# The loop over late work moved from the end of the expert passes to their middle

## The chip, the cores and the metric

The kernel runs on one core of a Trainium2 chip. It is one launch, written by hand for five engines: TensorE (PE, with its weight loads as PEld), VectorE (DVE), ScalarE (ACT), GpSimd (POOL) and SyncE (SP), which issues the large DMAs. The metric is the device time of the launch in microseconds. The kernel before took 912.62 us, the median of three runs (910.6 to 913.16).

## What is computed

One layer of a hybrid model on 256 tokens (128 of a prompt, 128 of a sample), width 1024: a mixer with three branches, then a mixture of 64 experts of width 256 of which each token uses 8, and a shared expert. The change touches only the experts:

```python
scores = jax.nn.sigmoid(jnp.einsum('btd,de->bte', h, w_router))
_, idx = lax.top_k(scores + b_router, TOP_K)
...
gate = jnp.sum(jax.nn.one_hot(idx, N_EXPERTS) * wts[..., None], axis=-2)
hid = jax.nn.silu(jnp.einsum('btd,edf->btef', h, w_exp_gate)) * jnp.einsum('btd,edf->btef', h, w_exp_up)
routed = jnp.einsum('btef,efd->btd', hid * gate[..., None], w_exp_down)
...
x = _layer_norm(ALPHA * x + g2 * (routed + shared), ln2_g, ln2_b)
```

All weights are float32. An expert is 1 MB for the gate, 1 MB for the up and 1 MB for the down matrix; 64 experts are 192 MB.

## The kernel before

**Slots and sets.** After the router, the tokens of each expert are numbered. A job is 32 slots for tokens of one expert; four jobs make a set of 128 slots (`QUAD`). `SET_GROUPS` has 26 sets (`N_SETS`), and says how many of the four jobs belong to one expert: `[2, 1, 1]` is a set with three experts, `[4]` one with a single expert. Which expert stands where is decided on the chip by rank of its token count. So a set has one to three loads (62 in all, `N_LOADS`). A load is one expert's weights, two fetches of 1 MB into one of 5 up homes (`load_up`, L600) and one of 1 MB into one of 6 down homes (`load_down`, L605). Load n uses the home of load n - 5 (up) or n - 6 (down) after it: SP waits with `up_done` or `y_done` for the set of that load.

**Late items.** What does not fit into the fixed sets (experts with more tokens than slots, and the experts that got no place) is listed as late items, two items of 64 slots to a pass. The number of late passes is known only at run time, at least 1, at most 32. Every engine reads it (`late_set_count`) and runs a loop (`Fori`).

**The order.** A turn is two sets; PE's order is written by hand (L1806 to L1836). `gather` picks the tokens of two sets into `x_g` by matmuls with a 0/1 matrix (`pick`), in high and low parts, into the PSUM banks `y_bank`; ACT and DVE copy them out. `up` multiplies by gate and up weights into `gu_bank`; ACT applies SiLU (`silu`), DVE multiplies (`hidden`). `turn_hidden` transposes, ACT copies to `hid_t`. `down` multiplies by the down weights into `y_bank`; ACT takes the high part (`y_high`), DVE the low part (`y_low`). `scatter` adds both to the tokens' sums in four PSUM banks by matmuls with `put_back`. A turn on PE: up of the odd set, gather of the turn, scatter, down, transpose, up of the even set, scatter, down, transpose. The work of several sets is thus interleaved, so that the small waits for ACT and DVE are covered. `y_bank` is shared by gather and down, `x_g` by a turn.

**SP's order.** `ups(s)` and `downs(s - 1)` by turns, in one queue: an instruction that waits holds all that stand behind it. After the last set's loads comes the loop with two late loads per pass, behind `late_free`, which PE gives once the homes are free (after set 23's down product) and at the end of each pass.

**The end.** After the late loop and the last scatter, `moe_done` lets DVE and ACT do the residual and the layer norm, 17 us, and SP stores the result.

## Time and profile before

| | |
|---|---|
| median of three runs | 912.62 us |
| profiled execution | 913.47 us, span 911.7 us |
| PE busy | 789.9 us, 87% |
| DVE, ACT, POOL busy | 278.7, 143.7, 49.1 us |
| chain that ended last | PE 54%, DMA 28%, SP's queue 5% |
| the fetches of expert weights, issue to landing | 16.6 to 21.6 us (median of each kind) |
| mean rate of DMA | 307 GB/s |

The span is the time from the first to the last instruction in the profile; the launch is 1.8 us longer. In the page's part 2 each character is one fortieth of the span, 22.8 us. The mixer ends at about slice 17, the rest are the experts. Shares of the whole span hide that the two halves have different limits.

### The profile page before, as it was taken

Reading aid. Unit: us, or ns where it says so; the run is one execution under the profiler, and the core shown is the slowest. Engines: PE = TensorE matmul, PEld = TensorE weight load, DVE = VectorE, ACT = ScalarE, POOL = GpSimd, SP = SyncE. Lnnn points to the kernel's source line nnn. Section 1 sums busy time; section 2 is a strip of 40 time slices with the busy share of each in tenths; the row PEclk is TensorE's granted clock in tenths of the full one; section 3 lists DMA queues with packets and bytes.
Section 4 is the critical chain, followed back from the end, with each engine's and each line's share of the span. In section 5 each row is a group of like instructions: output and inputs, shape, how many; then the busy total and the mean of one; then the engine's idle time right before and its main releaser. Section 6 shows DMA issues by size and latency. Waiting matters only on the chain.

```text
span 911.7 us, 11041 instructions
## 1 busy us (share of the span) xinstructions
PE 789.9 (87%) x4278; PEld 420.4 (46%) x4278; DVE 278.7 (31%) x610; ACT 143.7 (16%) x255; POOL 49.1 (5%) x64
## 2 busy tenths in 40 slices
PE   1799999888999999599998989978998988979881
PEld 0478467444554445564444534332552542425440
DVE  2111463754532418431221212111221212112116
ACT  1121322111113011200111111010110111101101
POOL 0000022332010001200000000000000000000000
PEclk8689999999999999789999999988998989989996
DMA  8954433556677097598999999999999999999701
GB/s 285 388 151 170 154 123 112 183 191 243 234 242 262 13 376 291 222 393 331 422 421 421 420 421 421 421 422 415 422 419 422 421 421 421 419 422 412 294 0 46
DMA packets 68004, 279.55 MB, mean 307 GB/s; under 512 B 8913, under 2 KB 10961, under 8 KB 43121
## 3 DMA queue, kind: packets, MB, share of 16 engines
q1 hardware_dynamic: 63888, 270.10, 74.4%
q0 software_dynamic: 2144, 5.84, 2.0%
q10 hardware_dynamic: 1920, 2.92, 0.9%
q8 instruction: 34, 0.56, 0.2%
q14 instruction: 18, 0.14, 0.0%
HBM read 277.23 MB, written 1.61 MB: 306 GB/s over the span
## 4 chain that ended last, share of the span: by engine, by line
PE 54%; DMA 28%; SPq 5%; issue 5%; DVE 4%; ACT 2%; POOL 2%; PEldq 0%; DVEq 0%; ACTq 0%; PEld 0%; POOLq 0%
DMA up_homes<-in_w_exp_up 25%; PE bank L1724 16%; PE bank L1479 10%; PE bank L1472 6%; PE bank L1614 3%; PE bank L1598 3%; PE bank L1748 3%; DMA up_homes<-in_w_ada 2%; SPq L603 2%; PE bank L1702 2%; PE bank L1452 2%; PE bank L1759 1%; PE bank L1624 1%; PE bank L1495 1%; SPq L612 1%
## 5 line engine op out<-in xcount | busy, mean ns | idle before, releaser
L1724 PE MATMUL bank<-up_homes,x_g 128*32 128x512 f32 (+2 forms) x1360 | 210.0, 655 | 41.8 <-DMA up_homes<-in_w_exp_up 39.8
L1724 PEld LDWEIGHTS bank<-up_homes,x_g 128*32 128x32 f32 (+2 forms) x1360 | 66.0, 127 | 165.9 <-issue 164.7
L1479 PE MATMUL bank<-up_homes,down_homes 128*128 128x512 f32 x256 | 114.7, 603 | 1.7 <-issue 1.7
L1748 PE MATMUL bank<-down_homes,hid_t 128*32 128x512 f32 (+2 forms) x552 | 94.6, 596 | 0.7 <-ACT hid_t L931 0.7
L1479 PEld LDWEIGHTS bank<-up_homes,down_homes 128*128 128x128 f32 x256 | 48.9, 195 | 62.7 <-issue 62.7
L1346 DVE SCALAR_TENSOR_TENSOR hid<-silu_g,slot_gate,bank 128x256 f32<-128x256 f32 x27 | 13.0, 481 | 202.4 <-ACT silu_g L921 202.4
L1356 DVE TENSOR_TENSOR y_lo<-bank,y_hi 128x512 fp32r<-128x512 f32 x54 | 35.0, 687 | 113.6 <-ACT y_hi L916 113.6
L1472 PE MATMUL bank<-down_homes,up_homes 128*128 128x256 f32 x288 | 66.1, 392 | 2.5 <-DVE down_homes L1029 1.9
L1472 PEld LDWEIGHTS bank<-down_homes,up_homes 128*128 128x128 f32 x288 | 56.3, 197 | 11.3 <-issue 3.6
L1759 PE MATMUL bank<-y_hi,put_back 128*128 128x512 f32 x108 | 45.7, 423 | 3.8 <-DVE y_lo L1356 3.8
L1702 PE MATMUL bank<-pick,h_hi 128*128 128x256 f32 x224 | 48.3, 298 | 0.0
L1748 PEld LDWEIGHTS bank<-down_homes,hid_t 128*32 128x32 f32 (+2 forms) x552 | 26.1, 116 | 43.7 <-issue 43.5
L1702 PE MATMUL bank<-pick,h_lo 128*128 128x256 f32 x224 | 45.7, 286 | 0.0
L921 ACT ACTIVATE silu_g<-bank 128x256 f32<-128x256 f32 x27 | 10.4, 384 | 219.0 <-PE bank L1724 219.0
L1759 PE MATMUL bank<-y_lo,put_back 128*128 128x512 f32 x108 | 43.1, 399 | 0.0
L1748 PE MATMUL bank<-down_extra,hid_t 128*32 128x512 f32 (+2 forms) x128 | 39.9, 596 | 0.0
L1702 PEld LDWEIGHTS bank<-pick,h_hi 128*128 128x128 f32 x224 | 35.3, 195 | 0.5
L700 POOL TENSOR_TENSOR lev_k<-up_homes,lev_e 128x256 f32<-128x256 f32 x28 | 26.9, 981 | 158.4 <-ACT lev_e L846 158.4
L1702 PEld LDWEIGHTS bank<-pick,h_lo 128*128 128x128 f32 x224 | 35.4, 194 | 0.0
L931 ACT ACTIVATE hid_t<-bank 128x256 f32<-128x256 f32 x27 | 10.3, 383 | 157.2 <-PE bank L1735 157.2
L1329 DVE COPY x_g<-bank 128x512 f32<-128x512 f32 (+1 forms) x28 | 18.8, 673 | 50.7 <-PE bank L1702 50.7
L1452 PE MATMUL bank<-up_homes,lev_q 128*32 128x512 f32 x64 | 12.4, 915 | 23.7 <-DMA up_homes<-in_w_ada 23.7
(242 smaller groups left out, 749.0 us busy)
## 6 DMA issues: line engine op xcount, KB each, us to landing
up_homes<-in_w_exp_gate SPq DMA_DIRECT2D x64, 1024.0 KB, 16.6
up_homes<-in_w_exp_up SPq DMA_DIRECT2D x64, 1024.0 KB, 19.2
down_homes<-in_w_exp_down SPq DMA_DIRECT2D x53, 1024.0 KB, 21.6
up_homes<-in_w_in SPq DMA_DIRECT2D x13, 2048.0 KB, 10.4
up_homes<-in_w_ada SPq DMA_DIRECT2D x12, 2048.0 KB, 8.9
down_extra<-in_w_exp_down SPq DMA_DIRECT2D x11, 1024.0 KB, 20.2
up_homes<-in_w_out SPq DMA_DIRECT2D x2, 2048.0 KB, 10.9
up_homes<-mod_dram POOLq DMA_DIRECT2D x4, 512.0 KB, 6.3
```

What stands on the lines that cost most here:

```text
L700: nc.gpsimd.tensor_tensor(own(lev_k[:, at % 2]), own(kgate[:, d, :, tok(g)]), own(lev_e[:, at % 2]), ALU.mult).then_inc(k_ready, 1)
L1329: nc.vector.tensor_copy(x_g[:, 2 * p:2 * p + 2, 0:n], y_bank[1][:, :].rearrange("p (k s) -> p k s", k=2)[:, :, 0:n]).then_inc(x_dve_ready, 1)
L1356: nc.vector.tensor_tensor(y_lo[:, h, :], y_bank[h][:, :], y_hi[:, h, :].bitcast(F32), ALU.subtract).then_inc(y_lo_ready, 1)
L1452: ins = mm(out[i * COLS:i * COLS + rows, :], cond[:, k, :], w[:, k, :], start=k < COL_GROUPS, stop=k >= KD - COL_GROUPS, tile_position=(0, ...
L1472: ins = mm(halves[:, a], w[:, k, ct * P:(ct + 1) * P], h_t[:, k, :], start=k == 0, stop=k == KD - 1)
L1479: ins = mm(out[:, :], h_t[:, k, tok(h)], w[:, k, :], start=k == 0, stop=k == KD - 1)
L1598: ins = mm(out[:, :], left[:, k, tok(g)], right[:, k, cols], start=k == 0, stop=k == n_k - 1)
L1614: ins = mm(out[:, :], h_t[:, k, tok(g)], w[:, k, :], start=k == 0, stop=k == KD - 1)
L1702: ins = mm(y_bank[p % 2][:, u * SETS * QUAD:(u + 1) * SETS * QUAD], part[:, g, 2 * p + u, :], pick[:, g].rearrange("p i s -> p (i s)"), st ...
L1724: ins = mm(gu_bank[slots, :].rearrange("p (b n) -> p b n", b=2), x_g[:, k, st * QUAD + slots.start:st * QUAD + slots.stop], w[i][:, k], st ...
L1748: ins = mm(y_bank[h][slots, :], hid_t[:, f, slots], w[i][:, f * D + h * BANK:f * D + (h + 1) * BANK], start=f == 0, stop=f == 1, **where)
L1759: ins = mm(acc_bank[2 * g + h][:, :], put_back[:, st, g, :], y[:, h, :], start=False, stop=True, skip_group_check=True)
```

## The change

The late loop is taken from the end and put between turn 5 and the rest of turn 6 (`LATE_TURN` = 13 // 2 = 6, `LATE_SET` = 12). The two late loads get the places 29 and 30 in the row of homes, and all later loads move up by two places. Homes that the late loop used are given free by a new semaphore, `late_over`, at the loop's end. The loop has its own semaphores, which count from zero, so that the counts of the fixed sets don't depend on the number of passes. In turn 6, PE does no gather before the loop: it completes sets 10 and 11 with their scatters, runs the loop, and then gathers for sets 12 and 13. At the end of the sets, the up product of set 25 is put behind the down product of set 24 and ahead of its scatter. The diff, cut; the bodies of `late_pass` on ACT and DVE hold the same operations as the loop bodies that are removed.

```diff
+LATE_TURN = TURNS // 2
+LATE_SET = SETS * LATE_TURN
+LATE_LOAD = FIRST_LOAD[LATE_SET]
...
+def place_of(load):
+    return load + 2 * (load >= LATE_LOAD)
+def is_late(place):
+    return LATE_LOAD <= place < LATE_LOAD + 2
...
+def set_of(place):
+    return next(s for s in range(N_SETS) if place_of(FIRST_LOAD[s + 1] - 1) >= place)
+def fetches(home_of, place):
+    return sum(home_of(p) == home_of(place) and not is_late(p) for p in range(place + 1))
...
-            def ups(s):
-                for load in range(FIRST_LOAD[s], FIRST_LOAD[s + 1]):
-                    at = up_home(load)
-                    if load >= UP_HOMES:
-                        sp.wait_ge(up_done, set_of(load - UP_HOMES) + 1)
+            def ups(s, loads=None):
+                for load in loads or range(FIRST_LOAD[s], FIRST_LOAD[s + 1]):
+                    place = place_of(load)
+                    at = up_home(place)
+                    if is_late(place - UP_HOMES):
+                        sp.wait_ge(late_over, 1)
+                    elif place >= UP_HOMES:
+                        sp.wait_ge(up_done, set_of(place - UP_HOMES) + 1)
...
+                    place = place_of(load)
+                    at = down_home(place)
+                    if is_late(place - DOWN_HOMES):
+                        sp.wait_ge(late_over, 1)
+                    elif place >= DOWN_HOMES:
+                        sp.wait_ge(y_done, 2 * (set_of(place - DOWN_HOMES) + 1))
...
-            for s in range(2, N_SETS):
+            for s in range(2, LATE_SET):
                 ups(s)
                 if s > 2:
                     downs(s - 1)
-            downs(N_SETS - 1)
+            downs(LATE_SET - 1)
             more = late_set_count(sp)
             with sp.Fori(0, more) as t:
                 e = [sp.value_load(late_expert[0:1, bass.ds(t * 2 + i, 1)], min_val=0, max_val=N_EXP - 1) for i in range(2)]
                 sp.wait_ge(late_free, val(Count(t, 1, 1)))
                 for i in range(2):
-                    load_up(N_LOADS + i, e[i])
+                    load_up(LATE_LOAD + i, e[i], late_up_in[i])
                 for i in range(2):
-                    load_down(N_LOADS + i, e[i])
+                    load_down(LATE_LOAD + i, e[i], late_down_in[i])
+            for s in range(LATE_SET, N_SETS - 1):
+                ups(s)
+                if s > LATE_SET:
+                    downs(s - 1)
+            downs(N_SETS - 2)
+            ups(N_SETS - 1)
+            downs(N_SETS - 1)
...
             for j in range(1, TURNS):
-                if j > 1:
+                if j == LATE_TURN:
                     y_high(2 * j - 3)
-                silu(2 * j - 1)
-                gather_out(j)
-                turned_out(2 * j - 1)
-                y_high(2 * j - 2)
+                    silu(2 * j - 1)
+                    turned_out(2 * j - 1)
+                    y_high(2 * j - 2)
+                    y_high(2 * j - 1)
+                    act.wait_ge(hid_ready, LATE_SET)
+                    act.wait_ge(scattered, LATE_SET)
+                    more = late_set_count(act)
+                    with act.Fori(0, more) as t:
+                        late_pass(t)
+                    gather_out(j)
+                else:
+                    if j > 1 and j != LATE_TURN + 1:
+                        y_high(2 * j - 3)
+                    silu(2 * j - 1)
+                    gather_out(j)
+                    turned_out(2 * j - 1)
+                    y_high(2 * j - 2)
                 silu(2 * j)
                 turned_out(2 * j)
             y_high(N_SETS - 3)
+            y_high(N_SETS - 2)
             silu(N_SETS - 1)
             turned_out(N_SETS - 1)
-            y_high(N_SETS - 2)
             y_high(N_SETS - 1)
...
             for j in range(1, TURNS):
-                if j > 1:
+                if j == LATE_TURN:
                     y_low(2 * j - 3)
-                picks(j)
-                hidden(2 * j - 1, 1)
-                gather_out(j)
-                places(2 * j - 1, 1, 2 * j - 2)
-                slot_out(j, 2 * j)
-                y_low(2 * j - 2)
+                    hidden(2 * j - 1, 1)
+                    places(2 * j - 1, 1, 2 * j - 2)
+                    y_low(2 * j - 2)
+                    y_low(2 * j - 1)
+                    dve.wait_ge(gathered, 4 * LATE_TURN)
+                    dve.wait_ge(turned, LATE_SET)
+                    dve.wait_ge(hid_ready, LATE_SET)
+                    dve.wait_ge(put_back_ready, LATE_SET)
+                    dve.wait_ge(scattered, LATE_SET)
+                    more = late_set_count(dve)
+                    with dve.Fori(0, more) as t:
+                        late_pass(t)
+                    picks(j)
+                    gather_out(j)
+                    slot_out(j, 2 * j)
+                else:
+                    if j > 1 and j != LATE_TURN + 1:
+                        y_low(2 * j - 3)
+                    picks(j)
+                    hidden(2 * j - 1, 1)
+                    gather_out(j)
+                    places(2 * j - 1, 1, 2 * j - 2)
+                    slot_out(j, 2 * j)
+                    y_low(2 * j - 2)
                 hidden(2 * j, 0)
                 places(2 * j, 0, 2 * j - 1)
             y_low(N_SETS - 3)
+            y_low(N_SETS - 2)
             hidden(N_SETS - 1, 1)
             places(N_SETS - 1, 1, N_SETS - 2)
-            y_low(N_SETS - 2)
             y_low(N_SETS - 1)
...
+            def late_pass(t):
+                places = [LATE_LOAD, LATE_LOAD + 1]
+                pe.wait_ge(late_pick_ready, val(Count(t, 1, 1)))
+                for g in range(G):
+                    ins = mm(slot_sum[:, 1, :], pick[:, g, 0:JOBS, :].rearrange("p i s -> p (i s)").bitcast(F32), sel[:, g, 0, :],
+                             start=g == 0, stop=g == G - 1)
+                ins.then_inc(late_slot_summed, 1)
+                for p in range(4):
+                    if p >= 2:
+                        pe.wait_ge((late_x_act_ready, late_x_dve_ready)[p % 2], val(Count(t, 2, 1)))
+                    for ins in gather_tiles(p):
+                        pass
+                    ins.then_inc(late_gathered, 1)
+                pe.wait_ge(late_x_act_ready, val(Count(t, 2, 2)))
+                pe.wait_ge(late_x_dve_ready, val(Count(t, 2, 2)))
+                for arrives in late_up_in:
+                    pe.wait_ge(arrives, val(Count(t, 32, 32)))
+                for ins in up_tiles(0, [2, 2], places):
+                    pass
+                ins.then_inc(late_up_done, 1)
+                pe.wait_ge(late_hid_ready, val(Count(t, 1, 1)))
+                pe.wait_ge(late_slot_ready, val(Count(t, 1, 1)))
+                for f in range(2):
+                    ins = nc.tensor.transpose(turn_bank[:, f * QUAD:(f + 1) * QUAD], hid[:, f::2], ident)
+                ins.then_inc(late_turned, 1)
+                pe.wait_ge(late_hid_t_ready, val(Count(t, 1, 1)))
+                for arrives in late_down_in:
+                    pe.wait_ge(arrives, val(Count(t, 16, 16)))
+                for h in range(2):
+                    for ins in down_tiles(h, [2, 2], places):
+                        pass
+                    ins.then_inc(late_y_done, 1)
+                pe.wait_ge(late_put_back_ready, val(Count(t, 1, 1)))
+                pe.wait_ge(late_y_lo_ready, val(Count(t, 2, 2)))
+                for ins in scatter_tiles(1):
+                    pass
+                nc.tensor.drain().then_inc(late_free, 1)
...
             for j in range(1, TURNS):
-                up(2 * j - 1, 1, *loads_of(2 * j - 1), j)
-                gather(j, 2 * j - 1)
-                if j > 1:
+                up(2 * j - 1, 1, j)
+                if j != LATE_TURN:
+                    gather(j, 2 * j - 1)
+                if j > 1 and j != LATE_TURN + 1:
                     scatter(2 * j - 3, 1)
-                down(2 * j - 2, *loads_of(2 * j - 2), x_out(j + 1))
-                late_is_free(2 * j - 2)
-                turn_hidden(2 * j - 1, j + 1)
-                up(2 * j, 0, *loads_of(2 * j), j + 1)
-                scatter(2 * j - 2, 0)
-                down(2 * j - 1, *loads_of(2 * j - 1), y_out(2 * j - 2))
-                late_is_free(2 * j - 1)
+                down(2 * j - 2, y_out(2 * j - 3) if j == LATE_TURN else x_out(j + 1))
+                turn_hidden(2 * j - 1, j if j == LATE_TURN else j + 1)
+                if j == LATE_TURN:
+                    scatter(2 * j - 2, 0)
+                    down(2 * j - 1, y_out(2 * j - 2))
+                    scatter(2 * j - 1, 1)
+                    more = late_set_count(pe)
+                    with pe.Fori(0, more) as t:
+                        late_pass(t)
+                    nc.tensor.drain().then_inc(late_over, 1)
+                    gather(j, 2 * j)
+                    up(2 * j, 0, j + 1)
+                else:
+                    up(2 * j, 0, j + 1)
+                    scatter(2 * j - 2, 0)
+                    down(2 * j - 1, y_out(2 * j - 2))
                 turn_hidden(2 * j, j + 1)
-            up(N_SETS - 1, 1, *loads_of(N_SETS - 1), TURNS)
             scatter(N_SETS - 3, 1)
-            down(N_SETS - 2, *loads_of(N_SETS - 2), y_out(N_SETS - 3))
+            down(N_SETS - 2, y_out(N_SETS - 3))
+            up(N_SETS - 1, 1, TURNS)
+            scatter(N_SETS - 2, 0)
             turn_hidden(N_SETS - 1, TURNS)
-            scatter(N_SETS - 2, 0)
-            down(N_SETS - 1, *loads_of(N_SETS - 1), y_out(N_SETS - 2))
-            more = late_set_count(pe)
-            with pe.Fori(0, more) as t:
-                s = Count(t, 1, N_SETS)
-                turn = Count(t, 1, TURNS)
-                gather(turn, s, 1)
-                up(s, 0, *late_loads(Count(t, 1, 0)), turn + 1)
-                scatter(s - 1, 1)
-                turn_hidden(s, turn + 1)
-                down(s, *late_loads(Count(t, 1, 0)), x_out(turn + 1))
-                nc.tensor.drain().then_inc(late_free, 1)
-            scatter(N_SETS - 1 + Count(more, 1, 0), 1)
+            down(N_SETS - 1, y_out(N_SETS - 2))
+            scatter(N_SETS - 1, 1)
             nc.tensor.drain().then_inc(moe_done, 1)
```

**SP, around set 12.** Ahead of the rows of before stand the fetches for set 11's up and set 10's down product; the rows are the first of three loads for set 12, the first of two down loads of set 11, and the first load of set 13.

```order
L612 TENSOR_LOAD load_expert [waits up_done]
...
L603 DMA up_homes<-in_w_exp_gate 128x2048
L603 DMA up_homes<-in_w_exp_up 128x2048
...
L612 TENSOR_LOAD load_expert [waits y_done]
...
L607 DMA down_homes<-in_w_exp_down 128x2048
...
L612 TENSOR_LOAD load_expert [waits up_done]
```

Now (the first two rows are set 11's down loads, `late_free` starts the late ones, then set 12, then set 13 at `late_over`, and the third load of set 13 with the down loads of set 12 behind it):

```order
L638 TENSOR_LOAD load_expert [waits y_done]
...
L633 DMA down_homes<-in_w_exp_down 128x2048
...
L574 TENSOR_LOAD late_sets [waits table_ready]
...
L629 ISA [waits late_free]
L629 DMA up_homes<-in_w_exp_gate 128x2048
L629 DMA up_homes<-in_w_exp_up 128x2048
...
L633 DMA down_homes<-in_w_exp_down 128x2048
...
L638 TENSOR_LOAD load_expert [waits up_done]
...
L638 TENSOR_LOAD load_expert [waits late_over]
...
L638 TENSOR_LOAD load_expert [waits up_done]
...
L638 TENSOR_LOAD load_expert [waits y_done]
```

The down loads of set 11 have moved ahead of the loop, set 12's up loads behind it, and set 13's first two wait for the loop's end.

**PE, sets 11 to 13.** The first rows of before are up of 11, slot sums of the gather, scatter of 9, down of 10, transpose of 11, up of 12.

```order
L1724 MATMUL bank<-up_homes,x_g 32x512 [waits up_in1,x_dve_ready,up_in4,x_act_ready,hid_ready]
...
L1691 MATMUL bank<-sel,pick 128x5 [waits hid_t_ready,pick_ready]
...
L1759 MATMUL bank<-y_hi,put_back 128x512 [waits y_lo_ready,put_back_ready]
...
L1748 MATMUL bank<-down_extra,hid_t 32x512 [waits down_in3,down_in2,x_act_ready,down_in1,hid_t_ready]
...
L1735 MATMUL bank<-cst,hid 128x128 [waits slot_ready,hid_t_ready,hid_ready]
...
L1724 MATMUL bank<-up_homes,x_g 32x512 [waits up_in2,up_in3,x_dve_ready,up_in0,x_act_ready,hid_ready]
```

Now up of 11, scatter of 9, down of 10, transpose of 11, scatter of 10, down of 11, scatter of 11, then the count of late passes, slot sums and up of the late pass, and the slot sums of turn 6:

```order
L1808 MATMUL bank<-up_homes,x_g 32x512 [waits up_in1,x_dve_ready,up_in4,x_act_ready,hid_ready]
...
L1860 MATMUL bank<-y_hi,put_back 128x512 [waits y_lo_ready,put_back_ready]
...
L1838 MATMUL bank<-down_extra,hid_t 32x512 [waits down_in3,down_in2,y_lo_ready,down_in1,hid_t_ready]
...
L1830 MATMUL bank<-cst,hid 128x128 [waits slot_ready,hid_t_ready,hid_ready]
...
L1860 MATMUL bank<-y_hi,put_back 128x512 [waits y_lo_ready,put_back_ready]
...
L1838 MATMUL bank<-down_homes,hid_t 32x512 [waits down_in5,y_lo_ready,down_in4,hid_t_ready]
...
L1860 MATMUL bank<-y_hi,put_back 128x512 [waits y_lo_ready,put_back_ready]
...
L574 TENSOR_LOAD late_sets [waits table_ready]
...
L1875 MATMUL bank<-sel,pick 128x5 [waits late_pick_ready]
...
L1808 MATMUL bank<-up_homes,x_g 64x512 [waits late_up_in1,late_up_in0]
...
L1775 MATMUL bank<-sel,pick 128x5 [waits hid_t_ready,pick_ready]
```

The scatters of 10 and 11 have no other set's product in front of them any more, and the gather of turn 6 has moved behind the loop.

**PE, the end of the sets.** In before, transpose of 24, up of 25, scatter of 23, down of 24, transpose of 25, scatter of 24, down of 25, the loop:

```order
L1735 MATMUL bank2<-cst,hid 128x128 [waits slot_ready,hid_t_ready,hid_ready]
...
L1724 MATMUL bank1<-up_homes,x_g 128x512 [waits x_dve_ready,up_in0,x_act_ready,hid_ready]
L1724 MATMUL bank1<-up_homes,x_g 128x512 x7
L1759 MATMUL bank5<-y_hi,put_back 128x512 [waits y_lo_ready,put_back_ready]
...
L1748 MATMUL bank3<-down_homes,hid_t 64x512 [waits down_in1,y_lo_ready,down_in0,hid_t_ready]
...
L1735 MATMUL bank2<-cst,hid 128x128 [waits slot_ready,hid_t_ready,hid_ready]
L1735 MATMUL bank2<-cst,hid 128x128
L1759 MATMUL bank5<-y_hi,put_back 128x512 [waits y_lo_ready,put_back_ready]
...
L1748 MATMUL bank3<-down_homes,hid_t 128x512 [waits y_lo_ready,down_in2,hid_t_ready]
...
L548 TENSOR_LOAD late_sets [waits table_ready]
```

Now transpose of 24, scatter of 23, down of 24, up of 25, scatter of 24, transpose of 25, down of 25, scatter of 25, end:

```order
L1830 MATMUL bank2<-cst,hid 128x128 [waits slot_ready,hid_t_ready,hid_ready]
L1830 MATMUL bank2<-cst,hid 128x128
L1860 MATMUL bank5<-y_hi,put_back 128x512 [waits y_lo_ready,put_back_ready]
...
L1838 MATMUL bank3<-down_homes,hid_t 64x512 [waits down_in3,y_lo_ready,down_in2,hid_t_ready]
...
L1808 MATMUL bank1<-up_homes,x_g 128x512 [waits x_dve_ready,up_in4,x_act_ready,hid_ready]
L1808 MATMUL bank1<-up_homes,x_g 128x512 x7
L1860 MATMUL bank5<-y_hi,put_back 128x512 [waits y_lo_ready,put_back_ready]
...
L1830 MATMUL bank2<-cst,hid 128x128 [waits slot_ready,hid_t_ready,hid_ready]
...
L1838 MATMUL bank3<-down_homes,hid_t 128x512 [waits y_lo_ready,down_in4,hid_t_ready]
...
L1860 MATMUL bank5<-y_hi,put_back 128x512 [waits y_lo_ready,put_back_ready]
...
L312 UNCONDITIONAL_BRANCH
```

Set 25's up product has moved behind scatter and down, and nothing but the last scatter follows set 25.

## Rows read from the trace of the kernel before

**Rows 1.** The page, parts 2 and 5: forty slices; a group of instructions.
```profile
DMA  8954433556677097598999999999999999999701
GB/s 285 388 151 170 154 123 112 183 191 243 234 242 262 13 376 291 222 393 331 422 421 421 420 421 421 421 422 415 422 419 422 421 421 421 419 422 412 294 0 46
...
L1702 PE MATMUL bank<-pick,h_hi 128*128 128x256 f32 x224 | 48.3, 298 | 0.0
```

**Rows 2.** View by stretches (windows), columns named in its first line.
```profile
core 0: us, PE busy (x) PEld busy (x) DVE busy (x) ACT busy (x) POOL busy (x), PEclk, DMA share, GB/s
440.00:840.00 400.00, 360.17 (x2444) 168.07 (x2443) 79.28 (x199) 51.95 (x111) 0.00 (x0) 0.94 1.01 420
```

**Rows 3.** View of the waits, PE, 440 to 815 us.
```profile
PE bank L1724 <- DMA up_homes<-in_w_exp_up: 39.8, 12, 5.8
```

**Rows 4.** Chain of waits, 560 to 665 us: start, duration, what.
```profile
570.42 8.53 PE bank L1724 x64
...
583.24 25.70 DMA up_homes<-in_w_exp_up
...
609.07 9.67 PE bank L1724 x64
...
619.90 8.90 DMA up_homes<-in_w_exp_up
...
641.64 21.90 DMA up_homes<-in_w_exp_up
```

**Rows 5.** View by stretches: a restart, and the end of the stream.
```profile
425.00:427.00 2.00, 2.00 (x18) 2.00 (x19) 0.09 (x1) 0.60 (x1) 0.00 (x0) 1.00 0.39 115
...
842.00:848.00 6.00, 5.71 (x34) 2.27 (x27) 1.29 (x2) 1.36 (x3) 0.00 (x0) 1.00 0.70 262
```

**Rows 6.** Timeline of SP, DMA issues: start, duration, line, out<-in.
```profile
424.89 0.33 SPq L603 DMA_DIRECT2D up_homes<-in_w_exp_gate  x1
...
579.67 0.33 SPq L603 DMA_DIRECT2D up_homes<-in_w_exp_gate  x1
...
844.48 0.33 SPq L603 DMA_DIRECT2D up_homes<-in_w_exp_gate  x1
```

**Rows 7.** Chain of waits, 800 to 895 us.
```profile
787.03 24.62 DMA up_homes<-in_w_exp_up
...
811.78 8.97 PE bank L1724 x64
...
821.74 4.02 PE bank L1702 x32
...
840.65 3.57 PE bank L1748 x32
...
844.99 6.87 PE bank L1724 x16
...
857.29 0.46 PE bank L1735 x2
...
860.11 3.62 PE bank L1759 x8
...
867.83 0.55 DVE y_lo L1356
...
870.12 0.91 PE bank L1691 x4
...
877.03 7.09 PE bank L1724 x32
884.12 2.05 PE bank L1759 x8
...
887.05 3.67 PE bank L1748 x16
```

**Rows 8.** Timeline of PE: start, duration, line, out<-in, [idle before].
```profile
592.35 0.83 PE L1691 MATMUL bank<-sel,pick 128*128 128x5 f32 x6
...
886.00 0.39 PE L1735 MATMUL bank<-cst,hid 128*128 128x128 f32 x2
...
892.12 0.50 PE L1759 MATMUL bank<-y_hi,put_back 128*128 128x512 f32 x1 [1.41 <-DVE y_lo L1356]
```

More of the change, by code:

```diff
@@ L635, in downs @@
                         sp.wait_ge(h_lo_ready, G)
-                    load_down(load, expert_of(load))
+                    load_down(place, expert_of(load))
             ups(0)
@@ L1736, in turn_hidden, with down_tiles, down, scatter_tiles @@
                 ins.then_inc(turned, 1)
-            def down(s, groups, loads, times, free):
-                pe.wait_ge(hid_t_ready, val(s + 1))
-                for load, count in zip(loads, times):
-                    pe.wait_ge(down_in[down_home(load)], val(16 * count(DOWN_HOMES)))
-                w = [down_home_at[down_home(load)] for load in loads]
+            def down_tiles(h, groups, places):
+                w = [down_home_at[down_home(place)] for place in places]
+                for f in range(2):
+                    for i, slots, where in pieces(groups):
+                        yield mm(y_bank[h][slots, :], hid_t[:, f, slots],
+                                 w[i][:, f * D + h * BANK:f * D + (h + 1) * BANK], start=f == 0, stop=f == 1, **where)
+            def down(s, free):
+                places = [place_of(load) for load in range(FIRST_LOAD[s], FIRST_LOAD[s + 1])]
+                pe.wait_ge(hid_t_ready, s + 1)
+                for place in places:
+                    pe.wait_ge(down_in[down_home(place)], 16 * fetches(down_home, place))
                 for h in range(2):
                     need(*free[h])
-                    for f in range(2):
-                        for i, slots, where in pieces(groups):
-                            ins = mm(y_bank[h][slots, :], hid_t[:, f, slots],
-                                     w[i][:, f * D + h * BANK:f * D + (h + 1) * BANK], start=f == 0, stop=f == 1, **where)
+                    for ins in down_tiles(h, SET_GROUPS[s], places):
+                        pass
                     ins.then_inc(y_done, 1)
-            def scatter(s, st):
-                pe.wait_ge(put_back_ready, val(s + 1))
-                pe.wait_ge(y_lo_ready, val(2 * s + 2))
+                if s == set_of(LATE_LOAD + 1 - UP_HOMES):
+                    nc.tensor.drain().then_inc(late_free, 1)
+            def scatter_tiles(st):
                 for g in range(G):
@@ L1758, in scatter @@
                         for y in (y_hi, y_lo):
-                            ins = mm(acc_bank[2 * g + h][:, :], put_back[:, st, g, :], y[:, h, :], start=False, stop=True, skip_group_check=True)
-                ins.then_inc(scattered, 1)
+                            yield mm(acc_bank[2 * g + h][:, :], put_back[:, st, g, :], y[:, h, :], start=False, stop=True, skip_group_check=True)
+            def scatter(s, st):
+                pe.wait_ge(put_back_ready, s + 1)
+                pe.wait_ge(y_lo_ready, 2 * s + 2)
+                for ins in scatter_tiles(st):
+                    pass
+                ins.then_inc(scattered, 1)
```

167 lines of the change are left out of this document (92 added, 75 removed).

## The prediction

> **What bounds the kernel now.** I read the page's forty slices first: from slice 20 to slice 36, about 433 to 843 us, the DMA engines move 412 to 422 GB/s in every slice but the tensor engine still has gaps [rows 1]. The view by stretches says it in one row: over 440 to 840 us DMA share 1.01 and 420 GB/s, PE busy 360 of 400 us [rows 2]. The waits confirm which end is late: PE stood 39.8 us in 12 stops in front of the up product, all for the fetch of expert weights [rows 3]. So the end of the weight stream, and what TensorE still has to do behind it, set the time; PE work that fits into those stops is free. A stretch in which the DMA engines have nothing to fetch is not, for the stream never catches up.
>
> One fetch below is 1 MB (the page's 1024 KB): an expert has two for the up product and one for the down product. Between the landing of set 12 (583.24 + 25.70 = 608.9) and of set 15 (641.64 + 21.90 = 663.5) the queue holds 22 fetches: 54.6 / 22 = 2.48 us each; I use 2.49, which is 1.049 MB at 421 GB/s [rows 4].
>
> **The late pass before.** It runs once (the gather has 224 = 14 x 16 matmuls per part: 13 turns and one pass [rows 1]). Its six fetches are issued from 844.48, when set 23's down product has ended, and the stream has just run dry: over 842 to 848 the share is 0.70, so 0.30 x 6 = 1.8 us are lost [rows 5, 6]. A restart costs: the first issue at 424.89 is followed by a share of 0.39 over 425 to 427, so full flow begins in effect at 425 + 0.61 x 2 = 426.2, 1.3 us after the issue [rows 5, 6]. With it the regular stream ended at 844.48 + 1.3 - 1.8 = 844.0; call that E. After the fetches PE is the bound: it works without a stop for weights from 811.78 on [rows 7].
>
> **Part 1: the late fetches go ahead of 14 sets' weights.** 6 x 2.49 = 14.9 us of stream that lay behind E now lie before it. E moves by +14.9. Nothing hides this.
>
> **Part 2: the stream runs dry in the middle.** This is the cost that the diff doesn't tell at once. All times on before's clock, up to set 11 nothing is changed.
> (a) Set 12's fetches no longer go out at 579.67; the late ones wait for set 10's down product. When the queue ends: a landing shows up 2.5 us after the mean end of its bytes (set 23: 811.64, and 14 fetches behind it, 34.9 us, would end at 846.5 instead of 844.0) [rows 4, 6, 7]. Set 12's six would end at 608.9 - 2.5; without them, and with the two of set 11's down product still in the queue, it is dry at 606.4 - 14.9 + 5.0 = 596.5. PE: set 11's up product ends at 592.4 (the gather began there), the gather is gone, scatter 2.0, down 3.6: 598.0; issue +0.3 (844.22 to 844.48), flow +1.3: 599.6 [rows 5 to 8]. Dry 3.1 us.
> (b) Then 12 fetches go through (late 6, set 12's 6, whose homes are free): 29.9 us, to 629.5. The next, set 13's, need the two late homes and wait for late_over. The chain to it, with the same pieces as at the end of before: y_hi and y_lo of set 10, 2.8 (857.29 to 860.11); scatter at the lower clock as there 3.6; down of set 11, 3.6; wait for y_lo 1.4 (890.7 to 892.12); scatter 2.1: 611.6. Count and picks 1.6 (868.5 to 870.12): 613.2. Late pass from slot sums to end of up product, 870.12 to 884.12, 14.0: 627.2. SiLU, product, transpose 1.2, copy 1.0 (886.00 to 887.05), down 3.7, wait 1.4, scatter 2.1: 636.6 [rows 7, 8]. Drain 0.2, SP's issue behind a wait 0.7 (578.95 to 579.67), flow 1.3: 638.8 [rows 4 to 6]. Dry 9.3 us.
> (c) Set 13's third up fetch waits for set 12's up product, and the down fetches of set 12 queue on SP behind it. The two that may go carry 4 x 2.49 = 10.0, to 648.8. PE from 636.8: slot sums, gather and copy 6.9 as in the late pass (870.12 to 877.03), up 7.1: 650.8, then 0.7 + 1.3: 652.8 [rows 7]. Dry 4.0 us. From there 12 fetches are free to go and the old rhythm holds: the homes are shifted by two, the distance in loads (5 and 6) is the same.
> Sum 3.1 + 9.3 + 4.0 = 16.4 us. No row shows this stretch, so from both sides: the scatter and the two gathers at the full clock (2.1 instead of 3.6; 821.74 has 4.0 for the gather, so 5.9 instead of 6.9) take 3.5 off; an up product that starts after a stop took 8.97 to 9.67 instead of 7.1 [rows 4, 7], and such a start for the late one and for set 12's, with one more slow scatter, adds up to 6.6. So 13 to 23.
>
> **Part 3: what is saved at the end.** Set 23's up product starts 32.2 us before E in both (811.78 and 844.0), because the last 14 fetches behind it are the same. Before, it is 82.4 us from there to the end of the last scatter (892.12 + 2.05: 894.2). After: to the end of set 24's transpose 33.2 (844.99). Set 25's up product no longer stands there, so set 23's scatter must wait for its y_lo: it starts 2.8 after the transpose in front of it (844.5), as 860.11 does after 857.29, at 847.3, and is slow as that one is: 3.6, ends 851.0. Down of 24, 3.6: 854.6. Up of 25, 6.9: 861.5; that it stands ahead of set 24's scatter hides the y_lo of 24 (without it 2.8 us and a slow scatter), and the scatter (2.1) hides SiLU and product of 25: 863.6. Transpose and copy 1.1, down 3.6, wait 1.4, scatter 2.1: 871.8 [rows 7, 8]. Saved 894.2 - 871.8 = 22.4 us. Set 25's weights land about E, ten us before they are wanted. If the clock stays up, 1.5 more; if the up product starts low, 2 less: 20.4 to 23.9.
> The number of instructions of PE, DVE and ACT is the same, and so are the bytes. The new semaphores take the place of old ones, wait for wait.
>
> **Sum.** +14.9 + 16.4 - 22.4 = +8.9 us. The profiled execution took 913.5 us (span 911.7), so 922.4; that is 0.9 above the median of the three runs, 912.6, and from there the sum is 921.5, which I take. With both ends of parts 2 and 3 together: 912.6 + 14.9 + 12.9 - 23.9 = 916.5 to 912.6 + 14.9 + 23.0 - 20.4 = 930.1.
>
> **Rivals.**
> 1. Faster: the middle never runs dry, or PE's stops soak it up. The change pays for itself only below 22.4 - 14.9 = 7.5 us of dry stream. If the late loop is as short as the DMA queue is long (29.9 us after 599.6, against 39.2 by my chain) and restarts cost nothing, the result is 912.6 - 7.5 = 905. For it: 39.8 us of PE stops look like room [rows 3], and half of my dry time is in (b), a chain of eight small waits. Against: the share of 1.01 leaves the stream no way to catch up [rows 2], and (b) is measured, piece by piece, within 2 us.
> 2. Nearly even: the dry spells are half as long (8 us), 913. Speaks for it: two of the three spells end with a restart of 1.3 us that I lay on top. Against: (b) alone is 9.3.
> 3. Worse: entering and leaving the loop stops the engines. Between DVE's last y_lo (868.4) and the late slot sums (870.12) lie 1.7 us, count, branch and picks together, but with the DMA engines idle [rows 1, 7]. In the middle any fetch of code meets a full weight queue. No row shows its price there; from below it is nothing, from above the 8.9 us of the weight fetch that landed soonest in the chain (619.90) [rows 4]. I take nothing, and 8.9 us at one jump on the chain of (b) gives 930.4.
> The Trainium skill, Runtime: NRT & Kernel Launch, section on instruction fetch, states that a taken branch to a page that isn't loaded forces a DMA fetch before execution goes on. By that rule (b) grows by a fetch at the loop's entry, and one at its end; the 1.7 us above leave no room for a slow one with free DMA engines, so the trace doesn't bear it out there, and with a full queue no run here shows it.
>
> **Chances.** Forecast 0.71; rival 3 (a cost at the jumps in the middle, 924 to 932) 0.12; rival 2 0.07; rival 1 0.10. Slower by over 0.3% (2.7 us, about what a measurement of this kernel tells from no change) 0.83, within 0.07, faster 0.10. The range, 914.5 to 929, leaves out rival 1, half of rival 2 and some 0.06 at the top.
>
> **What would show it.** In the profile after: three dips in the DMA row near 597, 630 and 650 us, together some 16 us, the middle one longest; one SP wait of about 30 us on late_over; no late gather behind set 25; the regular stream's end near 875 (844.0 + 14.9 + 16.4); up of 23 near 842 and from there 60 us to the end of the last scatter. I am wrong if the dips sum to under 8 us, if the stretch from up of 23 to the last scatter isn't 20 us shorter than 82.4, or if PE stops at the loop for more than 3 us with nothing that waits.

## The result, and the profile after

The changed kernel took 917.87 us (median of seven runs, 916.97 to 919.69), the kernel before 913.07 in the same series: ratio 1.0072, interval 1.0057 to 1.0087. It is slower, by 0.7% by this ratio; the two medians lie 4.8 us apart.

The page of the changed kernel, whose profiled execution took 917.87 us, answers to [rows 1]:

```profile
DMA  8963524556775197598999999995999999999911
GB/s 281 388 190 131 184 93 153 183 183 223 269 248 214 46 379 307 195 423 332 422 421 421 419 421 421 397 381 225 368 422 421 421 421 422 421 420 420 419 60 46
```

Slices 26 to 29 now fall to 397, 381, 225 and 368 GB/s; at the end slice 38, which carried 294 GB/s, carries 419, and only 39 and 40 are nearly empty (60 and 46). The view by stretches (columns as in [rows 2], share and GB/s last) has the three gaps between full flow:

```profile
590.00:602.00 12.00, 9.33 (x53) 5.03 (x50) 2.12 (x4) 1.75 (x4) 0.00 (x0) 0.86 0.72 294
...
626.00:647.00 21.00, 16.53 (x118) 9.83 (x122) 4.69 (x13) 2.96 (x6) 0.00 (x0) 1.00 0.53 196
647.00:655.00 8.00, 2.33 (x22) 0.69 (x14) 1.50 (x5) 0.77 (x2) 0.00 (x0) 0.89 0.77 291
655.00:870.00 215.00, 190.31 (x1274) 88.23 (x1278) 40.73 (x103) 26.77 (x57) 0.00 (x0) 0.93 1.01 421
870.00:880.00 10.00, 7.62 (x52) 3.29 (x46) 1.38 (x3) 1.36 (x3) 0.00 (x0) 1.00 0.36 151
```

By share the gaps cost 12 x 0.28 + 21 x 0.47 + 8 x 0.23 = 15.1 us; with the small gains of rounding between them taken off, single microseconds add up to 3.4, 9.7 and 1.8, together 14.9. By bytes against 421 GB/s it is more: 3.6 + 11.2 + 2.5 = 17.3 us. (GB/s: what the DMA engines moved in the stretch; 421 is full flow.) The last row puts the end of the stream at 870 + 0.36 x 10 = 873.6 us.

SP's wait for the end of the loop (columns: us in all, times, longest), forecast as about 30 us:

```profile
SPq L638 <- PEq L1956: 29.5, 1, 29.5
```

The chain of waits through the middle (start, duration, what), which answers to the pieces that the prediction took from [rows 7]:

```profile
592.38 3.57 PE bank L1838 x32
...
599.09 3.42 PE bank L1860 x8
602.51 3.62 PE bank L1838 x32
...
607.62 2.10 PE bank L1860 x8
...
611.80 0.65 PE bank L1875 x4
612.46 5.40 PE bank L1792 x32
...
618.68 7.10 PE bank L1808 x32
...
627.93 3.67 PE bank L1838 x16
...
633.09 2.08 PE bank L1860 x8
...
635.78 1.03 PE bank L1775 x8
636.80 4.01 PE bank L1792 x32
...
641.75 7.11 PE bank L1808 x64
...
650.02 6.96 DMA up_homes<-in_w_exp_up
```

Down of 10, scatter of 10 (3.4 us at the lower clock: granted 0.57 from 599.0 to 602.5), down of 11, scatter of 11, slot sums, gather and up of the late pass, its down product and scatter, then the slot sums, gather and up product of the next turn, and the fetch that had to wait for it. From the end of set 10's down product (595.95) to that of set 12's up product (648.86) it is 52.9 us; the prediction had 598.0 to 650.8, 52.8.

The end, from set 23's up product:

```profile
841.17 8.62 PE bank L1808 x64
...
876.09 2.08 PE bank L1860 x8
878.16 3.58 PE bank L1838 x16
881.75 7.07 PE bank L1808 x16
888.81 1.85 PE bank L1860 x8
...
891.36 3.71 PE bank L1838 x8
```

Set 23's up product, scatter of 23, down of 24 and up of 25, scatter of 24, down of 25: against [rows 7] the late pass is gone, and set 25's up product stands behind set 24's down product. PE's waits for weights over 440 to 850 us are what they were (39.8 us in 12 stops in [rows 3]):

```profile
PE bank L1808 <- DMA up_homes<-in_w_exp_up: 40.3, 11, 6.7
```

**A mark that is free of the start.** The first 400 us, which the change doesn't touch, differ from run to run by nearly as much as what is at stake: the first up product began between 395.8 and 401.1 us in the twelve profiles of this study, one of each kernel. So I compare the stretch from its start to the end of the last scatter; what follows took 17.3 to 17.5 us in all. Its ends, changed kernel (start, duration, line, operation):

```profile
398.70 1.51 PE L1808 MATMUL bank<-up_homes,x_g 128*64 128x512 f32 x6 [1.09 <-DVE x_g L1377]
...
898.26 0.40 PE L1860 MATMUL bank<-y_lo,put_back 128*128 128x512 f32 x1
```

and the kernel before:

```profile
400.80 1.51 PE L1724 MATMUL bank<-up_homes,x_g 128*64 128x512 f32 x6 [1.09 <-DVE x_g L1329]
...
893.84 0.39 PE L1759 MATMUL bank<-y_lo,put_back 128*128 128x512 f32 x1
```

898.66 - 398.70 = 499.96 us against 894.23 - 400.80 = 493.43: +6.5 us, the 0.7% of the ratio. (The two profiled executions differ by 4.4 because in the changed one the first up product started 2.1 us earlier.)

Even this stretch keeps some chance at its end. In the ten kernels with the new order of the last sets, set 23's scatter stands behind the same pause of 2.38 us. It took 2.08 us in five of them and 3.5 to 3.7 us in the other five, though TensorE's code is the same there in all ten. So the table below also has the time from the first up product to the start of set 23's up product, which lies ahead of it, and the scatter itself.

### The profile page after: what moved, and what is told of

Same layout as the page of the kernel before. It is cut to its first block, busy times and chain, and to the rows that moved or that the text cites. A ratio compares the mean times of both kernels' runs of the same rounds, so it can differ in the third digit from the quotient of the medians.

```text
span 916.1 us, 11033 instructions
## 1 busy us (share of the span) xinstructions
PE 784.6 (86%) x4278; PEld 417.2 (46%) x4278; DVE 278.5 (30%) x610; ACT 144.2 (16%) x255; POOL 49.2 (5%) x64
## 4 chain that ended last, share of the span: by engine, by line
PE 57%; DMA 26%; issue 5%; DVE 4%; SPq 3%; ACT 2%; POOL 2%; PEldq 1%; DVEq 0%; PEld 0%; ACTq 0%; POOLq 0%
DMA up_homes<-in_w_exp_up 23%; PE bank L1808 16%; PE bank L1563 10%; PE bank L1556 6%; PE bank L1838 4%; DMA up_homes<-in_w_ada 3%; PE bank L1698 3%; PE bank L1682 3%; PE bank L1860 2%; PE bank L1792 2%; PE bank L1536 2%; SPq L629 2%; PE bank L1708 1%; PE bank L1579 1%; POOL lev_k L739 1%
## 5 line engine op out<-in xcount | busy, mean ns | idle before, releaser
L1808 PE MATMUL bank<-up_homes,x_g 128*32 128x512 f32 (+2 forms) x1360 | 206.4, 643 | 43.2 <-DMA up_homes<-in_w_exp_up 40.3
L1556 PEld LDWEIGHTS bank<-down_homes,up_homes 128*128 128x128 f32 x288 | 56.0, 196 | 11.2 <-issue 3.4
L1377 DVE COPY x_g<-bank 128x512 f32<-128x512 f32 x26 | 18.0, 692 | 47.9 <-PE bank L1792 47.9
```

The source lines that it names most:

```text
L1556: ins = mm(halves[:, a], w[:, k, ct * P:(ct + 1) * P], h_t[:, k, :], start=k == 0, stop=k == KD - 1)
L1808: yield mm(gu_bank[slots, :].rearrange("p (b n) -> p b n", b=2), x_g[:, k, st * QUAD + slots.start:st * QUAD + slots.stop], w[i][:, k], st ...
```

## Experiments

Theory 1: the weight stream sets the time. The loop puts six fetches ahead of the rest and, through waits for homes, lets the stream run dry; the end of the sets gets shorter. "Stretch" is the mark above, "to up 23" the part of it up to the start of set 23's up product, "scatter" the scatter behind the pause of 2.38 us at the end (set 24's in the old order, set 23's in the new), "lost" the loss in bytes against 421 GB/s. The ratios come from all runs of a kernel (4 to 12 each, 7 to 21 of the kernel before), the other columns from its one profile; where they disagree, what the other runs did isn't shown.

| kernel | ratio to before, interval | stretch us | to up 23 | scatter | lost us |
|---|---|---|---|---|---|
| before | 1 | 493.4 | 411.0 | 3.62 | none in the middle |
| changed | 1.0072 (1.0057 to 1.0087) | 500.0 | 442.5 | 2.08 | 17.3 |
| e1_no_fetch | 1.0051 (1.0032 to 1.0070) | 499.9 | 442.5 | 2.08 | 30.3 |
| e2_old_end | 1.0081 (1.0062 to 1.0100) | 500.7 | 442.5 | 3.60 | 17.2 |
| e3_downs_first | 0.9988 (0.9974 to 1.0003) | 492.8 | 435.1 | 2.08 | 9.8 |
| e4_combo | 0.9955 (0.9940 to 0.9970) | 490.3 | 431.1 | 3.63 | 6.9 |
| e5_release | 1.0054 (1.0036 to 1.0072) | 500.0 | 442.5 | 2.08 | 17.0 |
| e6_end_only | 0.9977 (0.9962 to 0.9992) | 492.6 | 410.9 | 2.08 | none in the middle |
| e7_turn9 | 1.0061 (1.0040 to 1.0083) | 500.5 | 441.3 | 3.59 | 16.5 |
| e8_best | 0.9918 (0.9894 to 0.9942) | 490.5 | 431.0 | 3.46 | 6.1 |
| e9_short_chain | 0.9926 (0.9899 to 0.9952) | 490.4 | 430.9 | 3.47 | 6.2 |
| e10_short_after | 1.0075 (1.0046 to 1.0103) | 503.7 | 443.5 | 3.65 | 18.2 |

**Are the late bytes the cost, or the point that they can't pass?** e1_no_fetch (the two down fetches are shortened likewise):

```diff
-                    load_up(LATE_LOAD + i, e[i], late_up_in[i])
+                    at = up_home(LATE_LOAD + i)
+                    for b, w in enumerate((w_exp_gate, w_exp_up)):
+                        sp.dma_start(up_homes[:, at, b * PIECE:b * PIECE + DE], ...[:, 0:DE]).then_inc(late_up_in[i], 16)
...
```

> The changed kernel, but the late pass fetches only an eighth of each of its six weight blocks (0.75 MB instead of 6 MB) and computes with what the homes hold besides; so its output is not the reference's. Theory 1 (the stream is held by the chain of small waits in the middle: set 13's third fetch can't go before set 12's up product has ended, and the number of fetches ahead of that point doesn't matter): the dry spells grow from 14.9 us by 13.1 us (seven eighths of six fetches of 2.49) and the time stays, 917.9 within 1.5 us. Theory 2 (the dry spells are harmless, the late bytes ahead of the other weights are the cost): 13 us less, 905.

```profile
590.00:604.00 14.00, 11.33 (x70) 5.51 (x66) 2.13 (x4) 1.75 (x4) 0.00 (x0) 0.88 0.68 246
616.00:647.00 31.00, 25.50 (x163) 14.65 (x165) 6.57 (x21) 3.54 (x7) 0.00 (x0) 0.99 0.34 135
647.00:656.00 9.00, 3.07 (x26) 0.95 (x18) 1.50 (x5) 0.77 (x2) 0.00 (x0) 0.88 0.68 261
```

The stretch is 499.9, the same to a tenth, with 5.25 MB less to fetch; the loss in bytes went from 17.3 to 30.3, by 13.0 where 13.1 were forecast. Its median is 916.1, 4.3 us above the kernel before in its own series, where the changed kernel lay 4.8 above. So in the changed kernel the late bytes are free and the dry stream isn't a cost beside them: both are one wait, from the point where the queue runs out to set 12's up product.

**Fill the gap.** e3_downs_first, on SP:

```diff
+            ups(LATE_SET)
+            downs(LATE_SET)
+            ups(LATE_SET + 1)
+            for s in range(LATE_SET + 2, N_SETS - 1):
                 ups(s)
-                if s > LATE_SET:
-                    downs(s - 1)
+                downs(s - 1)
```

> The changed kernel with one change on SP: the three down fetches of set 12 stand ahead of set 13's up fetches instead of behind them. Theory 1: they fill 7.5 of the 9.7 us of the middle dry spell, the rest stays: 917.9 - 7.5 = 910.4, already below the kernel before (913.1). Rival (TensorE's chain through the loop is what the middle costs, the stream catches up): no change, 917.9.

```profile
588.00:600.00 12.00, 9.33 (x53) 4.96 (x50) 2.12 (x4) 1.75 (x4) 0.00 (x0) 0.85 0.74 294
632.00:640.00 8.00, 6.46 (x50) 5.71 (x52) 1.75 (x5) 1.19 (x2) 0.00 (x0) 1.00 0.72 245
640.00:653.00 13.00, 7.38 (x66) 2.52 (x58) 1.83 (x7) 0.77 (x2) 0.00 (x0) 0.93 0.83 330
```

7.2 us less than the changed kernel in the stretch (500.0 to 492.8), 7.5 less lost, 7.5 forecast. TensorE's order is the same in both, so this is the stream's share and not TensorE's chain. Against the kernel before it is no difference that the runs can tell.

**Let the two homes go earlier.** e5_release changes what SP waits for (in `downs` likewise, the last late down product):

```diff
-                        sp.wait_ge(late_over, 1)
+                        sp.wait_ge(late_up_done, late_count[0])
```

> The changed kernel, with one change: set 13's first two up fetches wait for the last late up product and no longer for the end of the loop (its down fetches for the last late down product). The order on SP is that of the changed kernel. Theory 1: the middle dry spell shrinks from 9.7 us to under 1, but the two blocks' ten us are then through earlier and the spell in front of set 13's third fetch grows by as much, since it waits for set 12's up product, whose place is set by TensorE's chain: no change in time, ratio to before 1.007. Rival (each dry spell is a cost of its own): 9 us less, ratio 0.997.

```profile
590.00:602.00 12.00, 9.34 (x53) 5.10 (x50) 2.12 (x4) 1.75 (x4) 0.00 (x0) 0.86 0.74 294
635.00:655.00 20.00, 12.65 (x107) 7.52 (x106) 3.57 (x12) 1.96 (x4) 0.00 (x0) 0.95 0.36 140
```

The middle gap and the third have become one of the same size (20 us at a share of 0.36), the stretch is 500.0 again. A fetch that comes sooner is worth nothing if the next in SP's queue can't.

**Both, and more blocks ahead.** e4_combo has e5's waits and this order:

```diff
+            ups(LATE_SET)
+            downs(LATE_SET)
+            ups(LATE_SET + 1, [first, first + 1])
+            downs(LATE_SET + 1)
+            ups(LATE_SET + 1, [first + 2])
+            ups(LATE_SET + 2)
...
```

> The changed kernel with these changes on SP: down fetches of set 12 ahead of set 13's up fetches; set 13's first two up fetches wait for the last late up product, not for the end of the loop; set 13's down fetches (which wait for the last late down product) stand ahead of its third up fetch. Theory 1: 22 fetches instead of 16 fit between the late fetches' start and the end of set 12's up product, so only the first dry spell (3.4 us) is left of 14.9: 917.9 - 11.5 = 906.4, 0.7% below the kernel before. Rival (TensorE's chain): 917.9. If the limit is somewhere in between, the profile shows a dry spell near 650 us.

```profile
590.00:602.00 12.00, 9.33 (x56) 4.82 (x49) 2.13 (x4) 1.75 (x4) 0.00 (x0) 0.87 0.72 292
602.00:665.00 63.00, 43.60 (x275) 23.22 (x277) 10.03 (x31) 5.88 (x12) 0.00 (x0) 0.89 1.01 422
665.00:675.00 10.00, 10.00 (x88) 6.19 (x84) 2.18 (x5) 1.58 (x3) 0.00 (x0) 1.00 0.72 285
```

The gaps near 630 and 650 are gone. I had forecast 11.5 us: set 23's up product starts 11.4 us earlier than in the changed kernel, and the loss in bytes is 10.4 less. The stretch fell by 9.7 only, to 490.3, because 1.7 us went back behind that start, most of it in the scatter (start, duration; 8.62 and 2.08 in the changed kernel):

```profile
830.14 8.77 PE bank L1819 x64
...
865.17 3.63 PE bank L1871 x8
```

A new gap stands at 667 us, 3.2 us by bytes. There every block that has a home is fetched, and the next waits for set 13's up product. e8_best asks whether that is a limit of its own; PE gives `late_up_free` after set 10's up product:

```diff
-                sp.wait_ge(late_free, val(Count(t, 1, 1)))
+                sp.wait_ge(late_up_free, val(Count(t, 1, 1)))
                 for i in range(2):
                     load_up(LATE_LOAD + i, e[i], late_up_in[i])
+                sp.wait_ge(late_free, val(Count(t, 1, 1)))
...
```

> e4_combo, and the late up blocks are fetched when set 10's up product has ended, 19 us before its down product. The first dry spell (3.3 us in e4_combo) goes. Theory 1a (homes and chain are the limit: e4_combo has a new dry spell of 2.8 us at 667 us, in front of set 13's up product's end, where all 28 blocks that have a home are through): what is gained in front comes back there, ratio as e4_combo, 0.9955. Theory 1b (the stream alone): 3.3 us less, 0.992.

```profile
590.00:602.00 12.00, 9.33 (x71) 3.89 (x64) 2.13 (x4) 1.75 (x4) 0.00 (x0) 0.96 1.02 423
648.00:656.00 8.00, 3.71 (x34) 1.25 (x26) 1.50 (x5) 0.77 (x2) 0.00 (x0) 0.97 0.79 314
666.00:676.00 10.00, 10.00 (x92) 6.26 (x88) 2.01 (x4) 1.58 (x3) 0.00 (x0) 1.00 0.64 251
```

The first gap is gone, but there is one near 651 us now (2.0 us by bytes), and the one at 667 has grown from 3.2 to 4.0: 6.1 us lost instead of 6.9, stretch 490.5 instead of 490.3, set 23's up product at 431.0 instead of 431.1. So in the profiles theory 1a holds: eleven homes and TensorE's chain are the limit now. The ratio of 0.9918 is what theory 1b forecast (0.992), and its interval only touches e4's. The profiled execution, 910.79 us, was the slowest of e8's six, with the latest start of all twelve; whether the start explains the rest (median 904.92) isn't shown. Both kernels are faster than the kernel before.

**The end of the sets by itself.** e2_old_end and e6_end_only are the two halves of the change, the moved loop alone and the new end alone; e2 on PE:

```diff
+            up(N_SETS - 1, 1, TURNS)
             scatter(N_SETS - 3, 1)
             down(N_SETS - 2, y_out(N_SETS - 3))
-            up(N_SETS - 1, 1, TURNS)
+            turn_hidden(N_SETS - 1, TURNS)
             scatter(N_SETS - 2, 0)
-            turn_hidden(N_SETS - 1, TURNS)
```

ACT, DVE and SP follow.

> The changed kernel with the order of before at the end of the sets (set 25's up product ahead of set 23's scatter, and its weights fetched ahead of set 24's down weights); the loop stays in the middle. Theory 1: the end of the stream stays; from the start of set 23's up product to the end of the last scatter 59.0 us (55.4 to the end of set 25's down product in before, 1.5 and 2.1) instead of 57.5, if the scatter of set 24 is slow after its wait as in before: 919.4; if it isn't, 917.9. Rival (the new order at the end carries the gain, since it takes set 25 off the wait for weights): 923 or more.

e6_end_only has the reverse of it in the kernel before, in PE's, ACT's, DVE's and SP's order.

> The kernel before with the new order at the end of the sets alone; the late loop stays at the end. Theory 1: the last set's up product no longer covers set 23's y_hi and y_lo (2.4 us of idle there, and a slower scatter if the clock falls), and covers those of set 24 (2.4 us idle and 1.5 us of slow clock less): set 25's down product ends between 867.2 and 868.8 instead of 867.2: ratio 1.000 to 1.002. Rival (the order gives a gain by itself): ratio 0.997 or less.

e2's scatter of set 24, on PE's timeline, and then e6's end on the chain:

```profile
887.54 0.77 PE L1858 MATMUL bank<-y_hi,put_back 128*128 128x512 f32 x1 [2.38 <-DVE y_lo L1402]
```

```profile
843.36 2.08 PE bank L1761 x8
...
849.03 7.06 PE bank L1726 x16
856.09 1.86 PE bank L1761 x8
...
858.65 3.71 PE bank L1750 x8
```

e2 is 0.8 us longer in the stretch than the changed kernel, e6 0.8 shorter than the kernel before: in these profiles the order is worth 0.8 us, and it exchanges one pause of 2.38 us for another. The gain hangs on the scatter behind the pause: slow in both profiles of the old order (0.63 us a step in e2, 3.6 in all), fast in these two of the new one (2.08). But the table has it slow in five of ten with the new order; there the order would cost 0.7 us instead (an estimate: 3.6 - 2.1 - 0.8). So its worth by itself isn't settled. For e2 I had named both cases. For e6 the ratio's interval leaves out my 1.000 to 1.002 and takes in the rival's 0.997; by the stretch it is 0.998, and where the rest of the 0.9977 lies isn't shown.

**Another place.** e7_turn9 has `LATE_TURN = 9`.

> The changed kernel with the loop in turn 9 of 13 instead of turn 6. Theory 1: the place does not matter but for the number of blocks that can go early. Set 18 has two experts, so all of set 19's up blocks and set 18's down blocks may go before set 18's up product has ended: the third dry spell (1.8 us) is filled, the others stay. 1.8 us less than the changed kernel, ratio 1.005. Rival (the cost comes from the clock or from code loading at this place): another sum of dry spells, by several us.

```profile
700.00:712.00 12.00, 9.35 (x54) 4.17 (x47) 2.12 (x4) 1.75 (x4) 0.00 (x0) 0.98 0.54 215
```

The third gap is gone as expected, but the first is 5.9 us by bytes instead of 3.6: set 17's up product takes 8.8 us there, set 11's took 7.1 in the changed kernel, so the down product behind it frees the late homes 1.7 us later, most of the difference. Up to set 23's up product it is 1.2 us less, where 1.8 were forecast; the stretch, 500.5, is half a microsecond more, for the scatter of set 23 was slow here. The place doesn't matter much.

**A shorter chain.** Two kernels leave out half of the late gather (e9 in e8_best, e10 in the changed kernel):

```diff
-                    for ins in gather_tiles(p):
+                    for ins in gather_tiles(p, (h_hi,)):
```

> e8_best, but the late pass gathers only the high parts (16 of 32 matmuls, 5.4 us down to 2.7 to 3.0); so the late items' output is not the reference's. It shortens TensorE's chain between set 10's down product and set 13's up product by 2.4 to 2.7 us and touches no fetch. Theory 1a (in e8_best this chain and the homes are the limit): the stretch from the first up product to the last scatter goes from 490.5 to about 488, and the dry spells by as much. Theory 1b (the stream is): no change, 490.5.

> The changed kernel with the same cut in the late pass (high parts only; output not the reference's). Theory 1: the third fetch of set 13 goes out 2.4 to 2.7 us earlier, the middle dry spell shrinks by that, and the stretch from the first up product to the last scatter goes from 500.0 to 497.5. If the time doesn't move, the chain isn't what holds the stream and the fetches are held by something else.

e10, the chain and the stretch of the late up product (granted clock third from the end):

```profile
601.06 4.85 PE bank L1838 x32
...
615.77 9.46 PE bank L1808 x32
```

```profile
615.50:626.00 10.50, 9.45 (x32) 3.02 (x32) 1.30 (x6) 0.38 (x1) 0.00 (x0) 0.76 0.99 413
```

The gather took 2.8 us instead of 5.4, but the late up product behind it took 9.5 instead of 7.1, at a granted clock of 0.76 instead of 1.00. In e9 it was 9.4, in the eight other kernels with the moved loop 7.1: nearly the whole saving went back to the clock. Set 11's down product took 4.85 instead of 3.6, but that isn't the cut's doing, for it runs ahead of the gather, and in e3, without the cut, it took as long:

```profile
600.92 4.82 PE bank L1840 x32
...
612.01 3.95 PE bank L1794 x32
616.76 7.10 PE bank L1810 x32
```

From the end of set 10's down product to that of set 12's up product it was 54.2 us in e10 instead of 52.9, and 54.1 in e9 instead of e8's 52.9. So the cut didn't shorten the chain, and the saving that both expectations speak of was never put to the test. In e10 the chain is 1.3 us longer, the loss 0.9 larger and set 23's up product 1.0 later, which fits theory 1; in e9 the chain is 1.2 longer and set 23's up product no later. Of e10's 3.7 us more in the stretch, 2.7 lie behind the start of set 23's up product: 1.1 in that product (9.75 for 8.62) and 1.6 in the scatter.

## Why the prediction was right

The sign and the mechanism held: the stream runs dry in the middle, and that and the late bytes outweigh what is saved behind its end. The size was too large; 8.9 us were forecast, the change cost 6.5 in the stretch and 4.8 between the medians, and 917.9 lies 3.6 below the 921.5.

- **Part 1, +14.9, and part 2, +16.4.** From the first up product to the end of the stream it was 844.0 - 400.8 = 443.2 us, and is 873.6 - 398.7 = 474.9: +31.7 against 31.3. The three gaps by share are 3.4, 9.7 and 1.8 against 3.1, 9.3 and 4.0. The third was sized too large: slot sums, gather and copy behind the loop took 6.0 us at the full clock (635.78 to 641.75), not 6.9, and the stream ran dry 13.0 us behind the start of those slot sums, not 12.0. By bytes the restarts cost 2.4 us more than by share. e1 corrects how the two parts are to be thought of. The prediction says of the late bytes that nothing hides them; seven eighths of them taken out changed nothing. The two parts are one wait, and splitting it into bytes and gaps is only bookkeeping as long as the bytes fit into it.
- **Part 3, -22.4: mis-sized, it was -24.9.** Set 23's up product starts 32.4 us ahead of the stream's end (32.2 forecast). From there it is 57.5 us to the last scatter, not 60.0. 1.5 us are set 23's scatter, which ran at the full clock (876.09, 2.08 us) where I had put the slow one (named as a possible 1.5 more; that it came so is luck, for it was slow in five of ten profiles), 0.3 the up product (8.62 for 8.97), 0.3 a pause in front of set 24's transpose that fell away; the last 0.4 are spread over the steps behind.
- **Rivals 1 and 2** fall: the gaps are above the 7.5 us at which the change would pay, and PE's stops for weights soak up nothing, 40.3 us as against 39.8; e3 shows that 7.5 us more of fetches in them bring it back to even.
- **Rival 3**: from the end of set 11's scatter (609.71) to the late slot sums it took 2.1 us, with the DMA engines at a share of 1.01; in the kernel before 1.7 with the engines idle. Leaving the loop took 0.6 us. So entering it under a full stream cost at most 0.4 us more than with idle engines. The Trainium skill (Runtime: NRT & Kernel Launch, Instruction fetch mechanics) states that a taken branch to a page that isn't loaded forces a fetch before execution goes on; whether one took place in either kernel no row shows.
- That the cover of the small waits is lost in the middle (2.4, 1.5, 2.1 us and so on) was forecast piece by piece; the sum came out within 0.1 us. That it is so close is partly luck: entering the loop took 0.5 us more than forecast, leaving it 0.4 more, the slot sums and gather behind it 0.9 less.
- A slip in the prediction's first paragraph: 433 to 843 us are slices 20 to 37 of [rows 1], not 20 to 36. Nothing rests on it.

Still open is how much a shorter chain would give, since in e9 and e10 the clock took the saving back, and what decides whether a scatter behind the pause is slow.

## What to carry over

When a transfer stream is the limit, the runs here suggest asking of each block of serial work put in its midst which fetch can't go before its end, and how many fetches with a free buffer stand in the queue ahead of that one; the time lost is the chain minus what those fetches take. Reordering the queue so that blocks with a free home go first (three down blocks, 7.2 us) did what releasing homes earlier did not, and both together turned a loss of 0.7% into a gain of 0.45% (e4). Where the untouched start of a program scatters by more than the effect, compare from a mark behind it in the profiles, and look at whether a step behind the last wait ran at another clock.

## What the chip did that I had not expected

The same pause of 2.38 us in front of a scatter was followed by 3.3 to 3.8 us in all ten kernels with the moved loop just before it (599.09 in the changed one) and in both with the old order at the end (860.11 in before, 887.54 in e2), at a granted clock of 0.50 to 0.58; with the new order at the end it was followed by 3.5 to 3.7 us in five kernels and by 2.08, at a clock of 1.00, in five. With matmuls removed just ahead of a long product (e9, e10) that product took 2.4 us longer, with the granted clock at 0.76 instead of 1.00 in e10's stretch. And a stream that restarts is short of bytes for longer than its busy share tells: over 626 to 647 us the share lost 9.9 us, the bytes 11.2.
